# Last output GEMM and final norm written out as one stage

**Profile.** One profiled execution on the slowest core, in us unless ns is written; L12 is line 12 of the kernel. 1 busy time (PEld: TensorE's weight loads), 2 busy tenths in 40 slices (PEclk: granted clock), 3 DMA queues, 4 the chain that ended last, 5 costly groups with the idle time before them and its releaser, 6 DMA issues. The chain is left out here.

```text
span 3160.0 us, 43363 instructions
## 1 busy us (share of the span) xinstructions
PE 2698.0 (85%) x15382; PEld 1723.5 (55%) x15382; DVE 1808.1 (57%) x3558; ACT 1126.9 (36%) x2621; POOL 720.6 (23%) x594
## 2 busy tenths in 40 slices
PE   8868869877788887878787878998989999899988
PEld 6658847432233333333222226887866776688876
DVE  6855467766766667666744556443166744554422
ACT  5523323343343434343433333222135455322211
POOL 0200000344444444545555540000010000000000
PEclk9989989998999999989999998999999999999999
DMA  4110023699999999999999982233131112232231
GB/s 146 63 56 5 6 92 107 260 417 397 395 391 421 412 413 413 414 420 416 414 421 420 420 369 87 93 93 116 50 113 54 61 61 61 83 97 93 80 128 45
DMA packets 116169, 679.60 MB, mean 215 GB/s; under 512 B 12856, under 2 KB 16952, under 8 KB 48312
## 3 DMA queue, kind: packets, MB, share of 16 engines
q0 software_dynamic: 73728, 536.90, 41.3%
q1 hardware_dynamic: 41144, 138.63, 13.3%
q10 hardware_dynamic: 1152, 2.10, 0.2%
HBM read 672.34 MB, written 7.86 MB: 215 GB/s over the span
## 5 line engine op out<-in xcount | busy, mean ns | idle before, releaser
L1743 PE MATMUL expert_total<-uv_rows,h 128*128 128x512 f32 x2048 | 1010.2, 634 | 271.6 <-ACT h L1838 271.1
L2022 DVE CUSTOM_DVE_ANT_0 uv_rows<-uv_rows,h_tok 128x1024 f32<-128x1024 f32 x512 | 622.0, 1226 | 486.3 <-DMA uv_rows<-in_peer_uv,expert_ids 483.1
L1743 PEld LDWEIGHTS expert_total<-uv_rows,h 128*128 128x128 f32 x2048 | 381.0, 199 | 896.8 <-issue 533.6
L1684 POOL DMA_INDIRECT uv_rows<-in_peer_uv,expert_ids x512 | 639.1, 1248 | 641.4 <-PE expert_total L1743 542.2
L1833 ACT ACTIVATE expert_acts<-expert_dots 128x1 f32<-128x1 f32 x512 | 103.7, 203 | 687.9 <-DVE expert_dots L2022 682.9
L261 PE MATMUL ffn_in_out<-ffn_h_hi,ffn_in_w_hi 128*128 128x512 f32 x704 | 281.3, 400 | 14.9 <-DVE ffn_in_w_lo L346 14.9
L263 PE MATMUL ffn_in_out<-ffn_h_hi,ffn_in_w_lo 128*128 128x512 f32 x704 | 279.9, 398 | 0.0
L262 PE MATMUL ffn_in_out<-ffn_h_lo,ffn_in_w_hi 128*128 128x512 f32 x704 | 279.8, 397 | 0.0
L338 DVE TENSOR_TENSOR ffn_in_w_lo<-ffn_in_w,ffn_in_w_hi 128x1024 fp32r<-128x1024 f32 x86 | 105.4, 1226 | 213.1 <-ACT ffn_in_w_hi L289 213.0
L1838 ACT ACTIVATE h<-const_sb,expert_weights 128x128 f32<-128x128 f32 x512 | 205.5, 401 | 16.7
L289 ACT CAST ffn_in_w_hi<-ffn_in_w 128x1024 fp32r<-128x1024 f32 x86 | 90.2, 1048 | 261.4 <-PE ffn_in_out L263 254.2
(11 more groups left out here) (429 smaller groups left out, 3987.1 us busy)
## 6 DMA issues: line engine op xcount, KB each, us to landing
ffn_in_w<-in_ffn_w_in SPq DMA_DIRECT2D x86, 512.0 KB, 3.5
mix_w<-in_w_in SPq DMA_DIRECT2D x39, 512.0 KB, 3.5
ffn_out_w<-in_ffn_w_out SPq DMA_DIRECT2D x14, 1408.0 KB, 6.1
w_in<-in_w_in SPq DMA_DIRECT2D x19, 512.0 KB, 3.5
uv_rows<-in_peer_uv,expert_ids POOLq DMA_INDIRECT x512, 12.3
wq_w<-in_peer_wq SPq DMA_DIRECT2D x15, 512.0 KB, 3.5
w_out_w<-in_w_out SPq DMA_DIRECT2D x14, 512.0 KB, 3.5
branches_w<-in_w_branches SPq DMA_DIRECT2D x15, 256.0 KB, 2.7
```

Source lines behind the costliest of these rows:

```text
L1684: nc.gpsimd.indirect_dma_start(out=uv[:, first + j].rearrange("p a d -> p (a d)"), out_offset=None, in_=uv_tab, in_offset=bass.IndirectOff ...
L1743: mm = nc.tensor.matmul(total[:, t % 2, half], diag[:, b], v[:, b, half * T:(half + 1) * T], start=False, stop=False)
L2022: a.tensor_tensor_reduce(out=u[:, b], in0=u[:, b], in1=h_tok[:, t], scale=1.0, scalar=0.0, op0=ALU.mult, op1=ALU.add, accum_out=dot[:, b:b ...
```

**Old kernel.**

- median of 3 runs: 3159.09 us (3154.5 to 3160.66)
- profiled execution, its own time: 3161.81 us
- its span: 3160.0 us
- PE, DVE, ACT, POOL busy: 85%, 57%, 36%, 23%
- last GEMM, first to last product: 3013.5 to 3135.9 us
- last eviction starts: 3135.97 us
- first scaled block starts: 3151.10 us
- stores issued, from: 3152.55 us

**Reference program.**

```python
D_FF = 2816
EPS = 1e-6

def _rmsnorm(x, g):
    xf = x.astype(jnp.float32)
    y = xf * lax.rsqrt(jnp.mean(xf * xf, axis=-1, keepdims=True) + EPS)
    return (y * g.astype(jnp.float32)).astype(x.dtype)

def _swiglu(x, w_in, w_out):
    gate, up = jnp.split(x @ w_in, 2, axis=-1)
    return (jax.nn.silu(gate) * up) @ w_out

def second_block(x, ...):
    ...
        x = x + 0.5 * _swiglu(_rmsnorm(x, n3_g[l]), ffn2_w_in[l], ffn2_w_out[l])
    return _rmsnorm(x, nf_g)
```

**Patch.** The GEMM and the norm become one function with one set of semaphores, its eight blocks written out. After each eviction (now ahead of the next block's split on VectorE) ScalarE squares the block and VectorE adds the square of the block before to one accumulator. At the end TensorE multiplies the accumulator and the last square, as weights, by one column of ones, which leaves the sums with tokens on partitions, in four columns. Root and reciprocal act on 128x4. Four matmuls with one column repeated as weights, against the identity, spread the result over all partitions into PSUM, where the scaling reads it.

```diff
-def rmsnorm(nc, tag, x, weight, ones, eps, store=None):
+def ffn_out_and_norm(nc, w, a_hi, a_lo, x, scale, weight, consts, eps, store):
...
+        acc, sq = sb("nf_acc", T), sb("nf_sq", 2, T)
+        root, rstd, epst = sb("nf_root", TT), sb("nf_rstd", TT), sb("nf_eps", 1)
+        out = ctx.enter_context(nc.psum_tensor("last_out", [P, RING, T], F32))
+        total = ctx.enter_context(nc.psum_tensor("nf_total", [P, TT, T], F32))
...
+        @block.tensor
+        def _(pe):
+            for n in range(KD):
+                s = n % SLOT
+                if n:
+                    pe.wait_ge(parted, n + 1)
+                if n >= RING:
+                    pe.wait_ge(free, n - RING + 1)
+                for k in range(KF):
+                    if n == 0 and k % size == 0:
+                        q = k // size
+                        if q < last:
+                            pe.wait_ge(piece_parted, q + 1)
+                        else:
+                            pe.wait_ge(parted, 1)
+                    nc.tensor.matmul(out[:, n % RING], w_hi[:, s, k], a_hi[:, k], start=(k == 0), stop=False)
+                    nc.tensor.matmul(out[:, n % RING], w_hi[:, s, k], a_lo[:, k], start=False, stop=False)
+                    mm = nc.tensor.matmul(out[:, n % RING], w_lo[:, s, k], a_hi[:, k], start=False, stop=(k == KF - 1))
+                mm.then_inc(done, 1)
+            one = consts("ones")[:, 0:1]
+            pe.wait_ge(summed, KD - 2)
+            for t in range(TT):
+                nc.tensor.matmul(total[:, t, 0:1], acc[:, tile(t)], one, start=True, stop=False)
+            pe.wait_ge(squared, KD)
+            for t in range(TT):
+                mm = nc.tensor.matmul(total[:, t, 0:1], sq[:, (KD - 1) % 2, tile(t)], one, start=False, stop=True)
+            mm.then_inc(totals, 1)
+            pe.wait_ge(inverted, 1)
+            for t in range(TT):
+                column = bcast(rstd[:, t:t + 1], 1, P)[:, :, 0]
+                mm = nc.tensor.matmul(out[:, 0, tile(t)], column, consts("ident"), start=True, stop=True)
+            mm.then_inc(spread, 1)
...
+            for n in range(KD):
+                act.wait_ge(done, n + 1)
+                if n + SLOT < KD:
+                    high(n + SLOT)
+                act.wait_ge(free, n + 1)
+                if n >= 3:
+                    act.wait_ge(summed, n - 2)
+                nc.scalar.activation(acc[:, :] if n == 0 else sq[:, n % 2], x[:, n], ACT.Square).then_inc(squared, 1)
+            act.wait_ge(eps_set, 1)
+            act.wait_ge(totals, 1)
+            nc.scalar.activation(root[:, :], total[:, :, 0], ACT.Sqrt, bias=epst[:, 0:1], scale=1.0 / D).then_inc(rooted, 1)
...
+            def add_square(n):
+                dve.wait_ge(squared, n + 1)
+                if n > 1:
+                    dve.wait_ge(summed, n - 1)
+                a.tensor_tensor(acc[:, :], acc[:, :], sq[:, n % 2], ALU.add).then_inc(summed, 1)
...
+            for n in range(KD):
+                dve.wait_ge(done, n + 1)
+                a.scalar_tensor_tensor(out=x[:, n], in0=out[:, n % RING], scalar=float(scale), in1=x[:, n],
+                                       op0=ALU.mult, op1=ALU.add).then_inc(free, 1)
+                if n + SLOT < KD:
+                    low(n + SLOT)
+                if n >= 2:
+                    add_square(n - 1)
             dve.wait_ge(rooted, 1)
-            nc.vector.reciprocal(rstd[:, :], rstd[:, :]).then_inc(own, 1)
-            dve.wait_ge(own, 2 + KD // 2)
+            a.reciprocal(rstd[:, :], root[:, :]).then_inc(inverted, 1)
+            dve.wait_ge(spread, 1)
             for k in range(KD):
-                nc.vector.scalar_tensor_tensor(out=x[:, k], in0=x[:, k], scalar=weight[:, k:k + 1],
-                                               in1=rstd[:, :], op0=ALU.mult, op1=ALU.mult).then_inc(normed, 1)
+                a.scalar_tensor_tensor(out=x[:, k], in0=x[:, k], scalar=weight[:, k:k + 1], in1=out[:, 0],
+                                       op0=ALU.mult, op1=ALU.mult).then_inc(normed, 1)
...
-        gemm(nc, f"{tag}_out", w_out, KF, [Operand(*a)], KD, AddTo(x, 0.5))
+        if final is None:
+            gemm(nc, f"{tag}_out", w_out, KF, [Operand(*a)], KD, AddTo(x, 0.5))
+        else:
+            ffn_out_and_norm(nc, w_out, *a, x, 0.5, final[0], consts, RMS_EPS2, final[1])
...
-        swiglu_ffn(nc, "ffn2", x, vec("n3"), consts, io["ffn2_w_in"], io["ffn2_w_out"])
-        rmsnorm(nc, "nf", x, vec("nf"), consts("ones"), RMS_EPS2, out.rearrange("p (k t) -> p k t", k=KD))
+        swiglu_ffn(nc, "ffn2", x, vec("n3"), consts, io["ffn2_w_in"], io["ffn2_w_out"],
+                   (vec("nf"), out.rearrange("p (k t) -> p k t", k=KD)))
```

More of the change, by code:

```diff
@@ L489, in vector, with sb @@
             nc.vector.tensor_tensor(at_block(self.m, n), ga, gb, ALU.add)
-def rmsnorm(nc, tag, x, weight, ones, eps, store=None):
+def ffn_out_and_norm(nc, w, a_hi, a_lo, x, scale, weight, consts, eps, store):
     with ExitStack() as ctx:
         signal = Signals(nc, ctx)
[L499 to L504, removed]
+        def sb(name, *shape, dt=F32):
+            return ctx.enter_context(nc.sbuf_tensor(name, [P, *shape], dt))
+        raw = sb("last_w", SLOT, KF, P)
+        w_hi, w_lo = sb("last_w_hi", SLOT, KF, P, dt=F32R), sb("last_w_lo", SLOT, KF, P, dt=F32R)
+        acc, sq = sb("nf_acc", T), sb("nf_sq", 2, T)
+        root, rstd, epst = sb("nf_root", TT), sb("nf_rstd", TT), sb("nf_eps", 1)
+        out = ctx.enter_context(nc.psum_tensor("last_out", [P, RING, T], F32))
+        total = ctx.enter_context(nc.psum_tensor("nf_total", [P, TT, T], F32))
+        size = 6
+        pieces = [slice(k, min(k + size, KF)) for k in range(0, KF, size)]
+        last = len(pieces) - 1
+        w_in = [signal(f"last_weights{b}") for b in range(SLOT)]
+        piece_in = [signal(f"last_piece{q}") for q in range(last)] + [w_in[0]]
+        rounded, parted, piece_rounded, piece_parted, done, free = map(signal, (
+            "last_rounded", "last_parted", "last_piece_rounded", "last_piece_parted", "last_products", "last_evacuated"))
+        eps_set, squared, summed, totals, rooted, inverted, spread, normed, stored = map(signal, (
+            "nf_eps_set", "nf_squared", "nf_summed", "nf_totals", "nf_rooted", "nf_inverted", "nf_spread", "nf_normed", "nf_stored"))
@@ L505, in rmsnorm, with source, tile @@
         block = ctx.enter_context(nc.Block())
+        def source(n):
+            return w[n * P:(n + 1) * P, :].rearrange("p (k n) -> p k n", n=P)
+        def tile(t):
+            return slice(t * P, (t + 1) * P)
         @block.sync
         def _(sp):
[L509 to L513, removed]
+            for q, piece in enumerate(pieces):
+                sp.dma_start(raw[:, 0, piece], source(0)[:, piece]).then_inc(piece_in[q], 16)
+            sp.dma_start(raw[:, 1], source(1)).then_inc(w_in[1], 16)
+            for n in range(SLOT, KD):
+                sp.wait_ge(parted, n - SLOT + 1)
+                sp.dma_start(raw[:, n % SLOT], source(n)).then_inc(w_in[n % SLOT], 16)
+            for k in range(0, KD, 2):
+                sp.wait_ge(normed, k + 2)
+                sp.dma_start(store[:, k:k + 2], x[:, k:k + 2]).then_inc(stored, 16)
+            sp.wait_ge(stored, 16 * (KD // 2))
@@ L515, in _, with high @@
         @block.scalar
         def _(act):
[L517 to L531, removed]
+            def high(n):
+                act.wait_ge(w_in[n % SLOT], 16 * (n // SLOT + 1))
+                nc.scalar.copy(w_hi[:, n % SLOT], raw[:, n % SLOT]).then_inc(rounded, 1)
@@ new lines, in _ @@
+            for q, piece in enumerate(pieces):
+                act.wait_ge(piece_in[q], 16)
+                nc.scalar.copy(w_hi[:, 0, piece], raw[:, 0, piece]).then_inc(piece_rounded if q < last else rounded, 1)
+            high(1)
+            for n in range(KD):
[6 more added lines that the diff above has]
+                nc.scalar.activation(acc[:, :] if n == 0 else sq[:, n % 2], x[:, n], ACT.Square).then_inc(squared, 1)
@@ L533, in _, with low @@
+            act.wait_ge(eps_set, 1)
+            act.wait_ge(totals, 1)
+            nc.scalar.activation(root[:, :], total[:, :, 0], ACT.Sqrt, bias=epst[:, 0:1], scale=1.0 / D).then_inc(rooted, 1)
         @block.vector
         def _(dve):
-            nc.vector.memset(epst[:, :], eps).then_inc(own, 1)
-            for k in range(1, KD, 2):
-                nc.vector.tensor_tensor(sq[:, k], x[:, k], x[:, k], ALU.mult).then_inc(own, 1)
+            a = nc.vector
+            def low(n):
+                dve.wait_ge(rounded, n + 1)
+                a.tensor_tensor(w_lo[:, n % SLOT], raw[:, n % SLOT], w_hi[:, n % SLOT].bitcast(F32), ALU.subtract).then_inc(parted, 1)
@@ new lines, in add_square @@
+            def add_square(n):
[3 more added lines that the diff above has]
+                a.tensor_tensor(acc[:, :], acc[:, :], sq[:, n % 2], ALU.add).then_inc(summed, 1)
+            a.memset(epst[:, :], eps).then_inc(eps_set, 1)
```

(10 more changed lines are left out.)

**Effect.** Change in run time: -0.25%.

| | before | after |
|---|---|---|
| median of 9 runs | 3156.18 us (3149.2 to 3162.07) | 3149.11 us (3142.23 to 3152.51) |
| ratio, 95% interval | | 0.9975 (0.9963 to 0.9987) |
| profiled execution, its own time | 3161.81 us | 3149.96 us |
| its span | 3160.0 us | 3148.2 us |
| last stage's first weight transfer issued | 3008.43 us | 3003.53 us |

The ratio is 7.9 us of 3156.18 (4.1 to 11.7). The two spans differ by 11.8 us: -4.90 ahead of the last stage, where the code is the same, +0.22 in the GEMM, -7.16 on the path, +0.04 behind it. So the part that the change can explain is the 7.2 us of the path.

The account below looks back on a forecast made before the run. TensorE was taken to set the time up to the last product, so only the path after it counted: its terms sum to 6.7 us instead of 15.1, saving 8.4 and giving 3150.7 us, 8 times in 10 between 3145 and 3156.

Parts of the forecast that it names:

- Nothing for the GEMM: In the GEMM's blocks: squares and additions go to ScalarE and VectorE, idle for 11 to 12 us of each 15 us block.
- A path of 6.7 us, saving 8.4: From the last product to the first scaled block: 6.7 us, range 5.5 to 10, saving 8.4 of 15.1.
- The root's table load of 1.28 us fits behind the sums: On ScalarE ahead of the root: the 1.28 us load is hidden behind the sums and adds nothing to the path.
- Spreading 1.0 to 2.0, likely 1.6: On TensorE ahead of the scaling: eight passes of 128 columns take 1.0 to 2.0 us, likely 1.6.
- Sixteen narrow passes 1.9 to 5.3, likely 2.7: Final sums on TensorE: one-column passes limited by loading weights, 0.12 us each at full clock, up to 0.33 at low.
- Hand-overs 0.5: On the path after the last product: all hand-overs together take 0.5 us.
- eviction and addition 1.38: At the path's start: eviction 0.69 us, then block 6's addition another 0.69, with block 7's square running beside it.
- Root 0.28 and reciprocal 0.19: On the path after the sums: the forecast put the root at 0.3 us and the reciprocal at 0.18.
- TensorE lost nothing between the blocks: Risk at seven block borders: VectorE evicting before splitting costs 2 us each, 14 in all, giving 3165 us; slower: 0.05.
- The low clock: Likelier miss: low clock through the whole tail, saving near 4 us, within 0.2%; chance of within 0.2%: 0.27.

**Why the prediction was right or wrong.**

The forecast was 3150.7 us (3145 to 3156), faster; measured were 3149.11 us, ratio 0.9975 (0.9963 to 0.9987). It held in direction and size, while two of its steps missed. That the time came out 1.6 us below the forecast is luck of the base: the forecast counted down from 3159.09 us, and the kernel before took 3156.18 in the nine runs. The saving itself was smaller than forecast, and only the traces show it: in whole times the saving is 4.1 to 11.7 us, which holds the forecast 8.4 and the 7.16 of the path alike.

The main cause is that seven of the norm's eight squares and five of the six additions that replace TensorE's summing of whole blocks went into idle time of ScalarE and VectorE between the GEMM's blocks, so that TensorE has two blocks left to sum at the end instead of eight. The path from the last eviction to the first scaled block fell from 15.13 to 7.97 us. With the GEMM and the norm in one stage but the squares still behind the last block it was 12.77; with the squares between the blocks and everything else wide, 8.82; with the four columns too, 7.97. So of 7.16 us the closed stage gives 2.36 (about 0.67 the border and 1.70 the same sixteen passes at a higher clock), the squares between the blocks 3.95 (5.16 on the sums, less 1.28 for a table load that came onto the path with them), the four columns 0.85. In the kernel before, the four columns alone lengthened the path to 18.58 us. The parts were added in this order; in another their shares differ.

- **"Nothing for the GEMM": right.** From the stage's first transfer issue to its last eviction it is 127.54 us before and 127.76 after, although squares, additions and the eviction ahead of the split are new there. The kernel with the old GEMM and only the four columns changed took 127.76 too, so the 0.22 is spread.
- **A path of 6.7 us, saving 8.4: the saving was 7.16.** The sum missed by 1.3 us: the table load, put at nothing, and the spreading were 1.28 and 0.49 too small, a few other terms together 0.5 too large.
- **"The root's table load of 1.28 us fits behind the sums": wrong.** It stands between the sums and the root, because the load waits on what is written last ahead of the root: before, the wait for a constant that was already set; after, the wait for the sums. With only these two waits swapped the load ran behind the last square again and the path was 6.81 us, near the forecast 6.7. The Trainium skill, *ScalarE: Activation LUTs*, section *What ACT_TABLE_LOAD costs*, gives about 1283 ns for the load and about 1380 ns of drain beside it; this case agrees on the first (1.28 us), but from the end of the sums to the start of the root on an idle ScalarE there are 1.37 us in all, and with the waits swapped the load began 0.02 us after the end of the square ahead of it, so no drain of that size stood there.
- **Spreading 1.0 to 2.0, likely 1.6: mis-sized, 2.09.** The granted clock was 0.50 in that stretch, so it cost the upper bound and a bit more.
- **Sixteen narrow passes 1.9 to 5.3, likely 2.7: 2.62,** eight at the full clock (1.05) and eight at 0.51 (1.57). That it fell so near the likely value is in part luck: half of the passes ran at each level, which at the forecast's prices (0.12 and 0.33 us a pass) gives 3.6 us; measured were 0.13 and 0.20.
- **Hand-overs 0.5, eviction and addition 1.38: 0.21 and 1.30.** Root 0.28 and reciprocal 0.19 came as read from similar rows.
- **The risks named.** TensorE lost nothing between the blocks, although the split is ready 9.0 us ahead of the last block in the kernel before (ended at 3111.80, first product at 3120.81), not over 10 as the forecast had it, and 9.1 after. The low clock came for part of the tail, not all of it; had it come for all, the forecast's own upper terms (5.3 and 2.0) leave a saving of about 5.4 us, not near 4.

The profiled executions differ by more, 11.8 us, as the one before reached the last stage 4.9 us later. Two profiles of the unchanged kernel after, 3003.53 and 3008.74 us at that point, show that this belongs to the execution. Likewise the kernel without the four columns was once measured at 0.9995 (0.9984 to 1.0005) and then, in the same rounds as the kernel after, at 0.9975 (0.9965 to 0.9986) beside 0.9974 (0.996 to 0.9988). The first was taken on another chip than the other two, and the kernel before moved as well, from 3153.82 to 3158.25 us. What moves the stages ahead stays open; it was not tried.

**What to carry to other kernels.**

Where a reduction follows a GEMM whose other engines idle (here 11 of 15 us a block), take its elementwise part and its additions block by block, and leave only the last block's share behind the end; that was worth more than making the tail's operations small. The cost of narrow passes on TensorE goes by their number, not by their columns, and here they ran at a lower clock besides: sixteen took 2.62 us where four full ones took 1.99, and sixty-four took 13.76 where sixteen full ones took 8.85. When a function on ScalarE needs another table, look in the timeline for the load, and write the wait that is satisfied early as the last one ahead of it.

**What the runs showed of the hardware that was not expected.**

- Closing the stage border saved more by the clock than by the border: with TensorE's pause cut from 2.16 to 1.49 us after the eviction's start, the same sixteen wide passes took 7.15 us at a granted clock of 1.00; before, they took 8.85, with 0.60 over the first 4.15 us. That the shorter pause is what kept the clock up was not tried by itself.
- Sixty-four one-column passes in a row ran at 0.50 for all of 13.76 us, with TensorE's records busy for 13.74 of it; during sixteen 512-column passes of the kernel before it rose from the low to the full level. The clock also fell during the sixteen narrow passes after the change, where four wide ones in their place kept 1.00.
- In these kernels a table load hung on the wait written last before its activation: 1.28 us on the path or off it by the order of two waits (path 7.97 and 6.81 us).
